# Layer 0's experts in trios: four experts in three units, 46 units for 50

## The edit

The table of units is now a string of kinds: s is one expert of up to 128 rows, d one expert in two units, p a pair, t a trio. A trio has three units for four experts of up to 96 rows: each unit has 96 rows of a main expert and 32 rows of the fourth, whose rows 0 to 31, 32 to 63 and 64 to 95 are in the three units. In TensorE's columns 96 rows are a group of 64 and a group of 32, so a trio unit has three groups. Layer 0 has 13 s, 13 p, 6 t and 1 d: 46 units, 18 of them in trios. Layer 1's units are as before. The slot of an expert is no longer its number modulo four; a plan takes the slot whose holder is done first.

```diff
 def expert_units(layer):
-    sizes = [1] * 4 + [1, 1, 2] * 14 + [2, 1, 1] if active_tiles(layer) == TILES else [2, 2] + ([1] + [2] * 7) * 4
+    kinds = "sssspsspsspsppspttstsptpttspdpppp" if active_tiles(layer) == TILES else "pp" + "sppppppp" * 4
     todo, n = [], 0
...
+    for kind in kinds:
+        if kind == "s":
+            todo.append(((n, 0, P),))
+            n += 1
+        elif kind == "d":
+            todo += [((n, 0, P),), ((n, P, P),)]
+            n += 1
+        elif kind == "p":
+            todo.append(((n, 0, P // 2), (n + 1, 0, P // 2)))
+            n += 2
+        else:
+            todo += [((main, 0, 96), (n + 1, 32 * j, 32)) for j, main in enumerate((n, n + 2, n + 3))]
+            n += 4
     return todo

+SLOTS = 4
+FIRST_SLOTS = (3, 0, 1, 2)
+def slot_plan(layer):
+    last = last_unit(layer)
+    slot, turn, earlier, holder = {}, {}, {}, {}
+    for n in range(EXPERTS):
+        if n < SLOTS:
+            s, turn[n], earlier[n] = FIRST_SLOTS[n], 0, None
+        else:
+            s = min(holder, key=lambda s: (last[holder[s]], s))
+            turn[n], earlier[n] = turn[holder[s]] + 1, holder[s]
+        slot[n], holder[s] = s, n
+    return slot, turn, earlier, holder

                         if n >= FIXED:
                             experts[n] = expert_at(n)
-                            sp.wait_ge(S["gu_filled"], unit[n - 4] + 1)
+                            if earlier[n] is not None:
+                                sp.wait_ge(S["gu_filled"], last[earlier[n]] + 1)
                             load_gate_up(n, experts[n])
...
                 if l + 1 < DEPTH:
-                    sp.wait_ge(S["d_filled"], unit[EXPERTS - 3] + 1)
+                    sp.wait_ge(S["d_filled"], last[holder[0]] + 1)
                     load_w_in(sp, l + 1, 0, 5)
-                    sp.wait_ge(S["gu_filled"], unit[EXPERTS - 2] + 1)
+                    sp.wait_ge(S["gu_filled"], last[holder[1]] + 1)
                     load_w_in(sp, l + 1, 5, DK)

                 def make_g(i):
-                    es, lo = todo[i], first_row(l, i)
-                    n = P // len(es)
...
+                    e, lo, n = todo[i][0]
+                    if len(todo[i]) == 1 or n == P // 2:
+                        ...
+                    at = 0
+                    for e, lo, n in todo[i]:
+                        ins = dve.tensor_tensor(one_hot[:, i % 2, 0:N, at:at + n], slots_iota[:, lo:lo + n].unsqueeze(1).broadcast_to([P, N, n]),
+                                                posm[:, 0:N, e:e + 1].broadcast_to([P, N, n]), ALU.is_equal)
+                        at += n
+                    return ins

-                def parts(es):
-                    n = P // len(es)
-                    return [(slice(h * n, (h + 1) * n), expert_slot(e)) for h, e in enumerate(es)]
-                def up(es, x, bank):
+                def columns(i):
+                    groups, row = [], 0
+                    for e, _, n in todo[i]:
+                        for size in (64, 32) if n == 96 else (n,):
+                            groups.append((slice(row, row + size), slot[e]))
+                            row += size
+                    return groups
+                def up(groups, x, bank):
                     for k in range(DK):
-                        for part, w in parts(es):
+                        for part, w in groups:
                             mm = pe.matmul(split(bank[part, :], (2, FE)), x_gT[:, x, k, part], slot_gu(w)[:, :, k, :], start=(k == 0), stop=(k == DK - 1))
                     return mm
-                def down(es, x):
+                def down(groups, x):
                     for c in range(2):
                         for k in range(2):
-                            for part, w in parts(es):
+                            for part, w in groups:
                                 mm = pe.matmul(banks[6 + c][part, :], hid_T[:, x, k, part], slot_dn(w)[:, k, 512 * c:512 * c + 512], start=(k == 0), stop=(k == 1))
```

More of the change, by code:

```diff
@@ L80 @@
 FIXED = 4
+SLOTS = 4
+FIRST_SLOTS = (3, 0, 1, 2)
+EXTRA_SLOT = 3
+GATHERED = 4
 CHOSEN, WEIGHED, KEYED, SORTED = 1, 2, 3, 4
@@ L128, in summed, with last_unit, fresh @@
     return active_tiles(layer) == LATENT_TILES
-def unit_of(layer):
-    return {n: i for i, ns in enumerate(expert_units(layer)) for n in ns}
-def first_row(layer, i):
+def last_unit(layer):
+    return {n: i for i, parts in enumerate(expert_units(layer)) for n, _, _ in parts}
+def fresh(layer, i):
     todo = expert_units(layer)
-    return P if i and todo[i] == todo[i - 1] else 0
-def fresh(layer, i):
-    return () if first_row(layer, i) else expert_units(layer)[i]
+    seen = {n for parts in todo[:i] for n, _, _ in parts}
+    return [n for n, _, _ in todo[i] if n not in seen]
+def slot_plan(layer):
[9 more added lines that the diff above has]
+    return slot, turn, earlier, holder
 def capacities(layer):
     rows = [0] * EXPERTS
-    for ns in expert_units(layer):
-        for n in ns:
-            rows[n] += P // len(ns)
+    for parts in expert_units(layer):
+        for n, _, r in parts:
+            rows[n] += r
     return rows
@@ L501, in slot_dn @@
             return ring[:, s * SLOT + GU_W:(s + 1) * SLOT].rearrange("p (j n) -> p j n", j=2)
-        def expert_slot(i):
-            return (i + 3) % 4
         SHARED_SLOT = 2
-        EXTRA_PLACE = EXPERTS - 4
-        EXTRA_SLOT = expert_slot(EXTRA_PLACE)
         psum_filled = sem("psum_filled")
@@ L546, in layer_sems @@
             many = {name: [sem(f"{name}{s}_{l}") for s in range(n)]
-                    for name, n in (("w_in_in", 1 if l else 3), ("gu_in", 4), ("dn_in", 4), ("gathered", 4), *(() if summed(l) else (("scattered", 2), ("y_in", 4))))}
+                    for name, n in (("w_in_in", 1 if l else 3), ("gu_in", SLOTS), ("dn_in", SLOTS), ("gathered", GATHERED), *(() if summed(l) else (("scattered", 2), ("y_in", 4))))}
             return {**named, **many}
@@ L639, in _ @@
                 sp.dma_start(slot_dn(SHARED_SLOT), a["w_sh_down"][l].rearrange("(p j) n -> p j n", j=2)).then_inc(S["shared_in"], 16)
-                todo, unit = expert_units(l), unit_of(l)
-                n_units = len(todo)
+                last = last_unit(l)
+                slot, turn, earlier, holder = slot_plan(l)
+                n_units = len(expert_units(l))
                 gates, ups = (a[name][l].rearrange("e (p k) f -> e p k f", k=DK) for name in ("w_gate", "w_up"))
@@ L646, in load_gate_up @@
                 def load_gate_up(n, e):
-                    s = expert_slot(n)
+                    s = slot[n]
                     for g, w in enumerate((gates, ups)):
@@ L681, in refill_down @@
                         if n >= FIXED:
-                            sp.wait_ge(S["d_filled"], unit[n - 4] + 1)
+                            if earlier[n] is not None:
+                                sp.wait_ge(S["d_filled"], last[earlier[n]] + 1)
                             load_down(n, experts[n])
@@ L712, in _ @@
                 n_extra = sp.value_load(extra_row[0:1, 0:1], min_val=0, max_val=MAX_EXTRA)
-                sp.wait_ge(S["d_filled"], unit[EXTRA_PLACE] + 1)
+                sp.wait_ge(S["d_filled"], last[holder[EXTRA_SLOT]] + 1)
                 with sp.If(n_extra > 0):
@@ L831, in _ @@
                     pool_linked(pool.memset(x_g, 0.0))
-                for i in range(AHEAD):
+                for i in range(GATHERED):
                     pool.wait_ge(S["idx_ready"], i + 1)
-                    gather(i % 4, i).then_inc(S["gathered"][i % 4], 16)
+                    gather(i, i).then_inc(S["gathered"][i], 16)
                 n_units = len(expert_units(l))
                 for i in range(n_units):
-                    if i + AHEAD < n_units:
-                        pool.wait_ge(S["idx_ready"], i + AHEAD + 1)
+                    if i + GATHERED < n_units:
+                        pool.wait_ge(S["idx_ready"], i + GATHERED + 1)
                         pool.wait_ge(S["xt_filled"], i + 1)
-                        gather(i % 4, (i + AHEAD) % LISTS).then_inc(S["gathered"][i % 4], 16)
+                        gather(i % GATHERED, (i + GATHERED) % LISTS).then_inc(S["gathered"][i % GATHERED], 16)
                     if i and not summed(l):
@@ L1408, in make_g @@
                 def make_g(i):
-                    es, lo = todo[i], first_row(l, i)
-                    n = P // len(es)
[L1412 to L1415, removed]
+                    e, lo, n = todo[i][0]
+                    if len(todo[i]) == 1 or n == P // 2:
+                        shape = [P, N, len(todo[i]), n]
+                        return dve.tensor_tensor(one_hot[:, i % 2, 0:N, :].rearrange("p t (h n) -> p t h n", n=n),
+                                                 slots_iota[:, lo:lo + n].unsqueeze(1).unsqueeze(1).broadcast_to(shape),
+                                                 posm[:, 0:N, e:e + len(todo[i])].unsqueeze(3).broadcast_to(shape), ALU.is_equal)
```

(49 more changed lines are left out.)

## What the kernel has to compute

```python
D_MODEL, N_EXPERTS, TOP_K, D_EXPERT = 1024, 64, 8, 256

def moe_ffn(h, w_router, router_bias, w_gate, w_up, w_down, w_sh_gate, w_sh_up, w_sh_down):
    T = h.shape[0]
    idx, wts = route(h, w_router, router_bias)          # 8 experts of 64 for each token
    e_flat = idx.reshape(-1)
    ...                                                 # rows sorted by expert, in blocks of 128
    def run_step(args):
        src_s, exp_s, w_s = args
        xb = h[src_s]
        a = jnp.einsum('nmd,ndf->nmf', xb, w_gate[exp_s])
        b = jnp.einsum('nmd,ndf->nmf', xb, w_up[exp_s])
        y = jnp.einsum('nmf,nfd->nmd', jax.nn.silu(a) * b, w_down[exp_s])
        return y * w_s[..., None]
    ...
    routed = jax.ops.segment_sum(y.reshape(n_rows, -1), src, num_segments=T)
    shared = (jax.nn.silu(h @ w_sh_gate) * (h @ w_sh_up)) @ w_sh_down
    return routed + shared
```

## Baseline

| | before |
|---|---|
| time, median of 3 runs | 1821.64 us (1820.27 to 1826.82) |
| the profiled execution's own time | 1821.21 us |
| its span in the trace | 1819.1 us |
| PE busy | 1642.1 us (90%) |
| DVE busy | 683.3 us (38%) |
| ACT busy | 340.1 us (19%) |
| DMA | 560.80 MB, mean 308 GB/s |
| PE's share of the chain that ended last | 82% |

### One profiled run, no edit

The page is one execution under the profiler, slowest core; times in us unless marked ns, Lnnn a source line. Parts: engine busy times, 40 slices in busy tenths (PEclk is TensorE's granted clock), DMA queues, the critical chain, the costliest instruction groups (busy, mean ns, idle before and its releaser), DMA issues.

```text
span 1819.1 us, 19983 instructions
## 1 busy us (share of the span) xinstructions
PE 1642.1 (90%) x6998; PEld 780.0 (43%) x6999; DVE 683.3 (38%) x1664; ACT 340.1 (19%) x745; POOL 232.5 (13%) x264
## 2 busy tenths in 40 slices
PE   3999888998999999999999747989799999999996
PEld 1445334554444444444444324555344444444442
DVE  1124445464222222222222156554444444444444
ACT  0222333101111111111111112241111111111111
POOL 1011120001112112111121032001100000000000
PEclk9999999999999999999999967998899999999998
DMA  9655675224799999999999795324499999999993
GB/s 373 226 195 197 218 270 209 102 107 178 262 394 415 415 411 407 402 394 396 379 381 378 278 333 171 141 89 175 161 397 417 420 418 419 415 419 415 407 420 130
DMA packets 116901, 560.80 MB, mean 308 GB/s; under 512 B 21536, under 2 KB 40288, under 8 KB 60096
## 3 DMA queue, kind: packets, MB, share of 16 engines
q1 hardware_dynamic: 87760, 464.35, 63.6%
q0 software_dynamic: 29040, 95.14, 14.0%
HBM read 557.25 MB, written 30.47 MB: 323 GB/s over the span
## 4 chain that ended last, share of the span: by engine, by line
PE 82%; DVE 8%; issue 5%; DMA 3%; ACT 1%; SPq 1%; POOL 0%; DVEq 0%; ACTq 0%
PE bank L1968 32%; PE bank L1976 17%; PE bank L1713 16%; PE bank L1956 5%; PE bank L1882 2%; PE bank L1728 2%; PE bank L1679 2%; DMA mods<-in_w_mod 2%; PE bank L1981 2%; DMA ring<-in_w_mod 1%; PE bank L2001 1%; PE bank L2002 1%; DVE ring L1236 1%; DVE arena L1561 1%; PE bank L1837 1%
## 5 line engine op out<-in xcount | busy, mean ns | idle before, releaser
L1968 PE MATMUL bank<-ring,arena 128*64 128x512 f32 (+1 forms) x2064 | 598.3, 599 | 15.6 <-issue 15.6
L1968 PEld LDWEIGHTS bank<-ring,arena 128*64 128x64 f32 (+1 forms) x2064 | 221.0, 154 | 332.4 <-issue 328.4
L1976 PE MATMUL bank<-ring,arena 128*64 128x512 f32 (+1 forms) x1032 | 307.8, 599 | 1.4 <-ACT arena L1072 1.4
L1713 PE MATMUL bank<-ring,arena 128*128 128x512 f32 (+3 forms) x720 | 286.4, 555 | 9.8 <-ACT arena L944 3.4
L1561 DVE TENSOR_TENSOR arena<-arena,bank 128x256 f32<-128x256 f32 x84 | 35.4, 422 | 505.5 <-PE bank L1968 458.1
L815 POOL DMA_INDIRECT arena<-h_d,row_idx x84 | 97.2, 1157 | 942.1 <-DVE row_idx L1423 499.4
L1713 PEld LDWEIGHTS bank<-ring,arena 128*128 128x128 f32 x720 | 135.3, 199 | 148.6 <-issue 131.8
L1976 PEld LDWEIGHTS bank<-ring,arena 128*64 128x64 f32 (+1 forms) x1032 | 104.6, 152 | 148.6 <-issue 147.6
L1067 ACT ACTIVATE arena<-bank 128x256 f32<-128x256 f32 x84 | 32.2, 383 | 551.6 <-PE bank L1968 551.6
L1728 PE MATMUL bank<-ident,arena 128*128 128x128 f32 (+1 forms) x382 | 60.7, 295 | 73.4 <-issue 33.9
L1956 PE MATMUL bank<-ident,arena 128*128 128x128 f32 x672 | 95.4, 287 | 1.8 <-DVE arena L1512 1.8
(11 more groups left out here) (205 smaller groups left out, 1291.5 us busy)
## 6 DMA issues: line engine op xcount, KB each, us to landing
ring<-in_w_gate SPq DMA_DIRECT2D x128, 1024.0 KB, 10.2
ring<-in_w_up SPq DMA_DIRECT2D x128, 1024.0 KB, 17.1
ring<-in_w_down SPq DMA_DIRECT2D x128, 1024.0 KB, 17.9
mods<-in_w_mod POOLq DMA_DIRECT2D x41, 1024.0 KB, 4.9
ring<-expert_rows SPq DMA_DIRECT2D x12, 1024.0 KB, 10.1
ring<-in_w_out SPq DMA_DIRECT2D x2, 4096.0 KB, 14.7
ring<-in_w_mod SPq DMA_DIRECT2D x1, 4096.0 KB, 14.1
ring<-in_w_in SPq DMA_DIRECT2D x2, 2048.0 KB, 28.7
```

The lines of the kernel that those rows point to most:

```text
L1713: mm = pe.matmul(b[:, 0:cols], lhs(k), rhs(k), start=(k == 0), stop=(k == n - 1))
L1968: mm = pe.matmul(split(bank[part, :], (2, FE)), x_gT[:, x, k, part], slot_gu(w)[:, :, k, :], start=(k == 0), stop=(k == DK - 1))
L1976: mm = pe.matmul(banks[6 + c][part, :], hid_T[:, x, k, part], slot_dn(w)[:, k, 512 * c:512 * c + 512], start=(k == 0), stop=(k == 1))
```

## Measured

Change in run time: +11.4%.

The changed kernel takes 2030.45 us (median of 4 runs, 2024.92 to 2032.01) against 1820.98 us before on the same chip: 1.114 of the time before, 95% interval 1.1105 to 1.1169. It is 209 us slower.

The account below looks back on a forecast made before the run. TensorE was taken to set the pace first and the transfers later: of 47 us less TensorE work transfers left 15 us at 398 GB/s (29 at about 409), about 3 us were given up, near 13 off 1821.6: 1809 us, 8 in 10 between 1786 and 1838.

Parts of the forecast that it names:

- the term of TensorE's work: Layer 0's expert stage: 50 units drop to 46, 4 x 11.87 = 47 us less work, if three column groups overlap as two do.
- The rival named: Trio units: 64- and 32-column groups overlap badly, adding 45 us; with waits for held weights about 1835 us; slower given 0.22.
- The transfers take back most of the saved work: Layer 0's expert stage: all 64 experts still load, bytes stay, so transfers eat most of the 47 us.
- The 13 us forecast for the whole change: Whole kernel: the sum of savings and losses, near 13 us off 1821.6.
- 15 at 398 GB/s: Layer 0's expert stage: at the early transfer rate it ends at 1022 instead of 1037 us, saving 15 us.
- the 213.8 MB of the forecast: Layer 0's expert stage: bytes to transfer from 485 us on, taken as unchanged by the change.
- 374 GB/s as nothing saved: Layer 0's expert stage: at the late transfer rate of 374 GB/s the change saves nothing.
- The later load of the next layer's input weights: End of layer 0's expert stage: load waits for the last unit's down step, part of 4.7 MB falls later, about 3 us lost.

## Afterwards

### Why the prediction was wrong

The prediction was 1809 us, between 1786 and 1838, with faster as the likeliest outcome; 2030 us was measured against 1821 before, far outside the range and on the other side.

The Trainium skill has the rule, in "TensorEngine Tiling (Array Packing)", section "Key Properties": "Mode switching requires drain: Changing tiling mode (not just tile) drains the TensorE". The runs agree: 64 and 32 columns behave as two modes, and nothing of one width runs beside the other. Whether the 0.13 us at a change is the emptying of the array or the load of the next weights, which has rows of 0.19 and 0.14 us there, no run separates.

**The step that failed** was the term of TensorE's work, 4 x 11.87 = 47 us taken off, "if three column groups overlap as two do". The rows of before showed only overlap between groups of one width, two of 64. The reading was right for pairs, though the starts quoted for 11.87 us are 11.61 and 11.86 us apart, both behind units of one expert. The next ones in the chain of before bear it out, with the down matmuls of a pair in the last line:

```profile
521.67 6.87 PE bank L1968 x16
533.53 6.87 PE bank L1968 x16
545.40 7.02 PE bank L1968 x32
...
1017.72 3.58 PE bank L1976 x16
```

From the pair at 509.79 it is 11.88 us to the next unit, then 11.86 and 11.87. Carrying this over to a mix of widths was wrong, and no row bore it out. The rival named was this very failure, but it was priced at 2.5 us for a trio unit, up and down together, 45 us in all, with no row behind the 2.5 or behind the waits that made up the rest to 1835 us. A worst case could be worked out from the rows: if the groups take two turns of full length, a trio unit costs 7.0 + 3.6 us more, 18 x 10.6 = 191 us, and the kernel 1821.6 - 47 + 191 = 1966 us. Measured were 238 us in these matmuls. That bound belonged in the rival, and the range with it.

**The sum of what happened.** From one trio unit to the next it is 25.3 to 25.6 us, 13.4 to 13.7 more than a unit of before (13.2 in the matmuls; the longer ones have lists of rows that take 0.46 us for 0.18). For 18 units that is 242 to 247 us, less 4 x 11.87 = 47.5 us for the units dropped: 195 to 200 us. The stage from its first gate matmul to the idle stretch behind its last down matmul grew from 608.9 us (428.7 to 1037.6) to 808.1 us (431.6 to 1239.7), by 199 us. It began 2.9 us later, the idle stretch behind it grew by 4.1 us, and what follows took 2.3 us less: together the 203.9 us by which the span grew.

**The transfers take back most of the saved work: right, but not reached by the change.** In the changed kernel TensorE is so slow that the transfers run at 215 GB/s between 700 and 800 us, and their limit plays no part. With each trio unit made of two 64-column groups, its rows 64 to 95 with the fourth expert's weights, the kernel took 1799.5 us, 23 us under the median of before beside it, and 1803.8 us with four 32-column groups. The 13 us forecast for the whole change were nearer than the 47 us of pure TensorE work, and the trace fits the reason given: with two groups of 64 TensorE was busy 92.5 of 100 us (600 to 700 us) while the DMA engines were at a share of 1.00 with 411 GB/s. No run lightened the transfers, so that they are the limit is read from this and not tested. Of the 47.5 us, 26.8 were left in the stage, where the forecast had 15 at 398 GB/s. About 9 us went into trio units that are up to 0.52 us longer than others even then (12.39 against 11.87 us), 6.4 us into more standing still of TensorE in the stage (20.9 us against 14.5); some 5 us are left, part of it in slower matmuls behind the waits. One reason for 26.8 instead of 15 is in the bytes: from 485 us on the stage moved 209 MB (529.5 us at 395 GB/s) and not the 213.8 MB of the forecast, as most of the 4.7 MB of the next layer's input weights now came behind it. The forecast also took 374 GB/s as nothing saved, where its sum gives an end at 1057 us, 20 us later than in the kernel before.

**The later load of the next layer's input weights: the size was right, the wait misread.** About 3 us were given up for it, for a wait for the last unit's down step. The load waits for the last unit but one. In the changed kernel it is issued at 1234.0 us, 5.7 us ahead of the idle stretch, in the kernel before at 1021.3 us, 16.3 us ahead (in each line the two issues, and the time of the first and the last):

```profile
L570 SPq DMA_DIRECT2D ring<-in_w_in x2: 395/456/517, 1021.3 to 1021.8; - x2
L588 SPq DMA_DIRECT2D ring<-in_w_in x2: 396/456/517, 1234.0 to 1234.4; - x2
```

Before, the load had landed at 1036.7 us, ahead of the last scatter of rows at 1038.4; now it lands at 1250.7 us, and the scatter is issued at 1240.5, while it runs. VectorE's wait for that scatter grew from 4.48 to 8.47 us, and the idle stretch of TensorE from 33.14 to 37.27 us, by 4.1. With the old table of units in the new code the load is issued 16.2 us ahead again and the idle stretch is 32.51 us; in the kernels with four groups of 32 and with two of 64 it is 37.27 and 38.22 us. So the loss comes with the table and fits the load's place, which no run moved by itself.

**Slots held for three units: no cost in the change.** TensorE's idle time ahead of the gate and up matmuls was 13.2 us after against 15.6 before. With the trios of two 64-column groups it was 21.1 us, and there the traces don't separate held slots from full transfers.

### What to carry to other kernels

Overlap of narrow column groups on TensorE held here among groups of one width only: when a tile of rows is shared unevenly, cut every group to the smallest width (here three of 32 and one of 32) instead of the fewest pieces. When a gain rests on an overlap that the trace shows in one shape, price the case without it from the full turns that the rows give, and set the range by that. And where a stage has two limits close together, here TensorE and the transfers at 409 GB/s, taking work from one brings only the distance to the other.

### What the runs showed of the hardware

- Four groups of 32 columns take 7.00 to 7.07 us for 64 records of 512 streamed columns, where one full-width group of 16 records takes 7.03: four narrow groups cost as one. The page "TensorEngine Tiling (Array Packing)" of the Trainium skill, section "When to Use Tiling", has 32 columns as fourfold column tiling, and the trace agrees.
- A 64 and a 32 group together take 15.90 us, as long as with another 32 group added (15.95 in the same view, 15.88 in the chain of waits); all of the 64 group first and the two 32 groups behind it take 14.07 us.
- The duration of one matmul record stays near 600 ns at any width and with or without overlap (592 ns at the median before and after). Only busy time over count, or the length of a run of records, shows that overlap was lost: 219 ns per record in a pair (7.02 / 32), 331 ns in a trio unit (15.88 / 48).
